# Compressing cached pages from channel-major copies, with part of a depthwise convolution on GpSimd

### What does this kernel compute?

```python
# layer 0, between two pointwise products
full = jnp.concatenate([prev, v], axis=1)                # 30 rows of history, then the tokens
c = lax.conv_general_dilated(full, w_dw[:, None, :], (1,), 'VALID', ..., feature_group_count=D_MODEL) + b_dw
n = (c - mu) * lax.rsqrt(var + EPS) * ln_g + ln_b        # mean and variance over the channels
out = jax.nn.silu(n) @ w_pw2

def compress(rows, w1, b1, w2, b2, pe):                  # once for keys, once for values
    ch = rows[:, :n16 * 16].reshape(B, n16, 16, N_KV, HEAD_DIM)
    first = jnp.einsum('bnsgd,sdh->bngh', ch, w1[:16])
    second = jnp.einsum('bnsgd,sdh->bngh', ch, w1[16:])
    z = first[:, :-1] + second[:, 1:] + (b1 + jnp.einsum('sd,sdh->h', pe, w1))
    return jax.nn.gelu(z) @ w2 + b2
```

### What does the change do?

A second copy of the cache is made on the host before the launch, with keys and values in the order that the first layer wants: for each page two halves of 128 partitions (row of the pair, head dimension) by 256 numbers. SyncE loads halves of sequences 1 to 7 page by page through plain transfers, GpSimd issues those of sequence 0; the gathers, `relay`, `turn` and the index arithmetic are gone. ScalarE and VectorE take high and low parts straight from the loaded pages, 1024 numbers of a partition at a time, for keys and values together. Results of alternate sequences use two pairs of PSUM banks. VectorE keeps the convolution of the prompt tokens of 7 of the 8 channel tiles, with up to four instructions behind each low part. GpSimd does the sample tokens of all tiles and the prompt tokens of tile 7: four instructions for each of 30 taps, two products and two sums. The copies of states to the outputs are issued ahead of that work, and the loops are unrolled.

```diff
+def compressed_cache(cache):                      # on the host
+    a = np.asarray(cache)[:, :, 0:2].reshape(NPOOL, PAGE // CS, 2, 4, 2, 2, NKV, HD)
+    return a.transpose(0, 2, 4, 7, 3, 5, 1, 6).reshape(NPOOL, 2, P, 256)
...
+        def load_half(eng, b, u, loaded):
+            for g in range(NGRP):
...
+                for k, n in enumerate(ns):
+                    eng.dma_start(STG[u][:, 4 * g + k, :, :, :].rearrange("p j c x -> p (j c x)"),
+                                  compressed[bass.ds(n, 1), u, :, :].rearrange("a p x -> p (a x)")) \
+                       .then_inc(loaded, 16)
+            def cached_halves():                  # SyncE
+                for b in range(1, NB):
+                    for u in range(2):
+                        sp.wait_ge(m["rt_ready"], KT * (b - 1) + 4 * u + 4)
+                        load_half(sp, b, u, gathered[u])
...
-                    for s in range(8):            # GpSimd
-                        pool.indirect_dma_start(
...
+            def taps_of(tap):                     # GpSimd
+                done = KT + 1 + 4 * (tap - 1)
...
+                pool.tensor_tensor(tapsS, fullS[:, :, :, tap:tap + NQ], w.broadcast_to([P, KT, NB, NQ]), ALU.mult) \
+                    .then_inc(m["tap_step"], 1)
+                pool.tensor_tensor(taps7, own[:, tap:tap + SEQ], wdw[:, tap * KT + KD:tap * KT + KT].broadcast_to([P, SEQ]),
+                                   ALU.mult).then_inc(m["tap_step"], 1)
+                pool.wait_ge(m["tap_step"], done + 1)
+                pool.tensor_tensor(csumS, csumS, taps.rearrange("p (k n) -> p k n", k=KT), ALU.add).then_inc(m["tap_step"], 1)
+                pool.wait_ge(m["tap_step"], done + 2)
+                pool.tensor_tensor(csum7, csum7, taps7, ALU.add).then_inc(m["tap_step"], 1)
...
-                        tr = pe.transpose(PS[5 + c][:, g * n:g * n + n], RL[0:n, c, g * P:g * P + P], ident[0:n, 0:n])
...
+            def cached_first(b, j):               # TensorE
+                i = KT * b + j
+                pe.wait_ge(m["rt_ready"], i + 1)
+                for c in range(2):
...
+                    for h in range(2):
+                        mm = product(cached_z(b, c), [w[:, c, KT * h + j, :] for w in w1s],
+                                     [x[:, j % 2, c, NKV * h:NKV * h + NKV * P] for x in RTs],
+                                     j == 0 and h == 0, j == KT - 1 and h == 1)
+                mm.then_inc(m["rt_used"], 1)
...
-                    act.activation(RL[0:n, c, :].rearrange("p (g s d) -> p s g d", g=NKV, s=2),
-                                   src.rearrange("p s (g d) -> p s g d", g=NKV), ACT.Copy).then_inc(m["rl_ready"], 1)
...
+            def cached_high(b, j):                # ScalarE
+                i, u = KT * b + j, j // 4
...
+                if i > 1:
+                    act.wait_ge(m["rt_used"], i - 1)
+                act.activation(RTs[0][:, j % 2, :, 0:NKV * P].rearrange("p c (n x) -> p c n x", x=32),
+                               STG[u][:, :, j % 4, :, :].rearrange("p n c x -> p c n x"), ACT.Copy).then_inc(m["rt_high"], 1)
...
+            def cached_low(b, j):                 # VectorE
+                i = KT * b + j
+                dve.wait_ge(m["rt_high"], i + 1)
+                hi, lo = [x[:, j % 2, :, 0:NKV * P].rearrange("p c (n x) -> p c n x", x=32) for x in RTs]
+                dve.tensor_tensor(lo, STG[j // 4][:, :, j % 4, :, :].rearrange("p n c x -> p c n x"), hi,
                                   ALU.subtract).then_inc(m["rt_ready"], 1)
+            def taps_of(n, upto):
+                for i in range(n, upto):
+                    tap, k = i // KD, i % KD
+                    o = csum[:, k, 0:SEQ]
+                    dve.wait_ge(m["conv_step"], i - KD + 1)
+                    dve.scalar_tensor_tensor(o, full[:, k, tap:tap + SEQ], wdw[:, tap * KT + k:tap * KT + k + 1], o,
+                                             ALU.mult, ALU.add).then_inc(m["conv_step"], 1)
+            n, last = KD, TAPS * KD
+            for b in range(NB):
+                for j in range(KT):
+                    cached_low(b, j)
+                    if n < last:
+                        taps_of(n, min(n + 4, last))
+                        n = min(n + 4, last)
+                        if n == last:
+                            dve.wait_ge(m["conv_step"], last)
+                            dve.wait_ge(m["tap_step"], KT + 1 + 4 * (TAPS - 1))
+                            dve.wait_ge(m["conv_turned"], 1)
+                            dve.tensor_reduce(stat[:, 0, :], csum[:, :, :].rearrange("p k t -> p t k"), AX_X, ALU.add) \
+                                .then_inc(m["ssum_ready"], 1)
```

More of the change, by code:

```diff
@@ L61 @@
 CREDIT = 2
+RT = NKV * P + NKV
+KD = KT - 1
 NG = 3 * NH
@@ L183, in program @@
         HF, HR = both("H", 2 * KT * T)
-        GF, GR = both("G", 14968)
+        GF, GR = both("G", 14976)
         kcT = sb("kcT", P, NB, 2, P)
@@ L188, in program @@
         vcp = sb("vcp", P, 2, P)
-        rows = sb("rows", P, 2, 6, 256)
+        rowsf, rowsR = both("rows", 2 * 6 * 256)
+        rows = area(rowsf, 0, 2, 6, 256)
         rowsS = sb("rowsS", TS, 6, 256)
@@ L257, in program @@
         fullS = full[:, :, PROMPT_W:].rearrange("p k (b r) -> p k b r", b=NB)
-        rowsf = rows[:, :, :, :].rearrange("p t c d -> p (t c d)")
         selb_kept = rowsf[:, 0:PAST]
-        convS = rowsf[0:TS, 0:D]
-        convP = rowsf[0:HIST, D:2 * D]
+        convS = HF[0:TS, 0:D]
+        convP = HF[0:HIST, D:2 * D]
         hist = rowsf[0:120, 0:2 * D].rearrange("p (h d) -> p h d", h=2)
         vr = rowsf[:, 2 * D:2 * D + 3 * P]
-        STG = [area(GF, 4720 + u * 4096, 8, 512) for u in range(2)]
+        STG = [area(GF, 4720 + u * 4096, NPAGE, 4, 2, 32) for u in range(2)]
         w1 = W[:, :, :].rearrange("p c (j h) -> p c j h", h=P)
         w1s = [area(SR, part * 4096, 2, 16, P) for part in range(2)]
-        RTs = area(HR, 0, 2, 2, 514), area(GR, 12912, 2, 2, 514)
+        RTs = area(rowsR, 0, 2, 2, RT), area(GR, 12912, 2, 2, RT)
+        taps = tmp[:, 0:2, :].rearrange("p a t -> p (a t)")[:, 0:KT * TS]
+        taps7 = tmp[:, 2, 0:SEQ]
         w1x = area(GF, 0, 2, 32, P)
@@ L349, in slabs @@
                     for u in range(2):
+                        if u and between:
+                            between()
                         for sem_, n in first[u]:
@@ L402, in sp_program @@
             sp.dma_start(const[:, rest], ins["const"][:, rest]).then_inc(m["consts_loaded"], 16)
[L403 to L407, removed]
+            sp.dma_start(ptrow[:, :], ins["page_table"].rearrange("(a b) k -> a (b k)", a=1)).then_inc(m["ptrow_loaded"], 16)
             for h in range(2):
@@ L499, in sp_program @@
             sp.wait_ge(m["y_stored"], 48)
-        CREDIT_H = 1
         def pool_program(pool):
@@ L508, in pool_program @@
             pool.memset(HF[:, 0:1], 0.0).then_inc(m["pool_step"], 1)
-            pool.wait_ge(m["idx_ready"], 1)
+            pool.wait_ge(m["ptrow_loaded"], 16)
             pool.wait_ge(m["evac_done"], OUTS_DOWN00 + CREDIT)
[L511 to L519, removed]
-                    for s in range(8):
-                        pool.indirect_dma_start(
-                            out=STG[u][:, s, :], out_offset=None, in_=pairs,
-                            in_offset=bass.IndirectOffsetOnAxis(ap=cslot[:, 8 * u + s:8 * u + s + 1], axis=0)) \
-                            .then_inc(gathered[u], 16)
-            pool.dma_start(outs[5].rearrange("b t c g d -> b (t c g d)")[:, 0:(WIN - NQ) * 512],
-                           ins["state_kv_win"].rearrange("b t c g d -> b (t c g d)")[:, NQ * 512:]) \
-                .then_inc(m["stored"], 16)
-            pool.dma_start(outs[7][0, :, 0:HIST - NQ, :], ins["state_conv"][0, :, NQ:, :]).then_inc(m["stored"], 16)
+            for u in range(2):
+                load_half(pool, 0, u, first_gathered[u])
+            pool.wait_ge(m["evac_done"], OUTS_DOWN00 + KT + CREDIT)
+            pool.wait_ge(m["hist_out"], 4)
+            pool.wait_ge(m["full_zeroed"], 1)
+            own = full[:, KD, :]
+            csum7, csumS = csum[:, KD, 0:SEQ], csum[:, :, SEQ:]
+            tapsS = taps.rearrange("p (k b r) -> p k b r", k=KT, b=NB)
+            pool.tensor_scalar(csum7, own[:, 0:SEQ], wdw[:, KD:KD + 1], vecs[:, V_BDW + KD:V_BDW + KD + 1], ALU.mult, ALU.add) \
+                .then_inc(m["tap_step"], 1)
+            for k in range(KT):
+                pool.tensor_scalar(csumS[:, k, :].rearrange("p (b r) -> p b r", b=NB), fullS[:, k, :, 0:NQ], wdw[:, k:k + 1],
+                                   vecs[:, V_BDW + k:V_BDW + k + 1], ALU.mult, ALU.add).then_inc(m["tap_step"], 1)
             pool.wait_ge(m["conv_rows"], 4)
@@ L535, in pool_program @@
                     .then_inc(m["conv_stored"], 16)
+            pool.dma_start(outs[5].rearrange("b t c g d -> b (t c g d)")[:, 0:(WIN - NQ) * 512],
```

(90 more changed lines are left out.)

141 lines of the change are left out of this document (27 added, 114 removed).

### What did one profiled run look like?

One profiled execution on the slowest core, in us unless ns is written; L12 is line 12 of the kernel. 1 busy time (PEld: TensorE's weight loads), 2 busy tenths in 40 slices (PEclk: granted clock), 3 DMA queues, 4 the chain that ended last, 5 costly groups with the idle time before them and its releaser, 6 DMA issues.

```text
span 1762.3 us, 32831 instructions
## 1 busy us (share of the span) xinstructions
PE 1678.0 (95%) x11514; PEld 1552.9 (88%) x11514; DVE 1137.5 (65%) x2157; ACT 713.9 (41%) x1103; POOL 226.5 (13%) x339
## 2 busy tenths in 40 slices
PE   6999999899999979999998999999989998999998
PEld 5999999788788768999998999999767667999997
DVE  6666556589888677665554566554776665766654
ACT  4333334355555554333333333333555543433322
POOL 0000004054444300000000000000322440000000
PEclk9999999799999979999999999999799999999999
DMA  5556567244434554554579555557216776555543
GB/s 149 151 146 171 160 168 217 72 122 126 134 106 130 208 174 120 144 155 130 148 195 191 152 147 143 139 148 168 97 49 212 252 252 158 134 143 143 144 138 107
DMA packets 376386, 266.16 MB, mean 151 GB/s; under 512 B 30879, under 2 KB 361106, under 8 KB 375008
## 3 DMA queue, kind: packets, MB, share of 16 engines
q1 hardware_dynamic: 351824, 203.40, 41.9%
q0 software_dynamic: 16224, 57.48, 10.4%
q10 hardware_dynamic: 8256, 4.19, 1.6%
HBM read 261.37 MB, written 12.64 MB: 155 GB/s over the span
## 4 chain that ended last, share of the span: by engine, by line
PE 87%; DVE 7%; DMA 2%; ACT 2%; issue 1%; SPq 1%; DVEq 0%; ACTq 0%
PE PSA L590 24%; PE PSA L591 23%; PE PSA L592 23%; PE PSA L691 3%; PE PSA L1001 3%; PE PSA L933 2%; PE PSA L961 1%; DVE S_f32r L1531 1%; PE PSA L893 1%; DMA W<-in_w_kv 1%; PE PSA L786 1%; PE PSA L902 1%; PE PSA L920 1%; ACT S_f32r L1147 1%; DVE S_f L2012 1%
## 5 line engine op out<-in xcount | busy, mean ns | idle before, releaser
L590 PE MATMUL PSA<-H_f32r,S_f32r 128*128 128x320 f32 (+1 forms) x2080 | 688.2, 331 | 23.8 <-DVE H_f32r L1671 23.2
L592 PE MATMUL PSA<-H_f32r,S_f32r 128*128 128x320 f32 (+1 forms) x2080 | 672.3, 323 | 0.0
L591 PE MATMUL PSA<-H_f32r,S_f32r 128*128 128x320 f32 x1824 | 569.6, 312 | 0.0
L1531 DVE TENSOR_TENSOR S_f32r<-W,S_f32r 128x2048 fp32r<-128x2048 f32 (+1 forms) x178 | 365.1, 2051 | 128.6 <-ACT S_f32r L1147 121.2
L590 PEld LDWEIGHTS PSA<-H_f32r,S_f32r 128*128 128x128 f32 x2080 | 397.5, 191 | 35.5 <-issue 23.2
L1147 ACT ACTIVATE S_f32r<-W 128x2048 fp32r<-128x2048 f32 (+1 forms) x178 | 305.3, 1715 | 268.3 <-PE PSA L592 226.9
L592 PEld LDWEIGHTS PSA<-H_f32r,S_f32r 128*128 128x128 f32 x2080 | 397.2, 191 | 12.0
L591 PEld LDWEIGHTS PSA<-H_f32r,S_f32r 128*128 128x128 f32 x1824 | 347.7, 191 | 0.5
L591 PE MATMUL PSA<-G_f32r,S_f32r 128*128 128x320 f32 (+1 forms) x960 | 321.0, 334 | 0.0
L1180 ACT ACTIVATE tmp<-tmp 128x320 f32<-128x320 f32 x96 | 45.3, 472 | 443.1 <-DVE tmp L1608 443.1
L590 PE MATMUL PSA<-G_f32r,S_f32r 128*128 128x320 f32 x704 | 218.3, 310 | 0.9 <-DVE S_f32r L1531 0.9
(11 more groups left out here) (255 smaller groups left out, 1562.9 us busy)
## 6 DMA issues: line engine op xcount, KB each, us to landing
W<-in_w_ff_in SPq DMA_DIRECT2D x176, 512.0 KB, 5.0
W<-in_w_ff_out SPq DMA_DIRECT2D x64, 704.0 KB, 4.7
G_f<-in_cache_kv SPq DMA_DIRECT2D x160, 128.0 KB, 2.7
G_f<-in_cache_kv POOLq DMA_DIRECT2D x96, 128.0 KB, 3.5
W<-in_w_pw SPq DMA_DIRECT2D x16, 512.0 KB, 5.3
W<-in_state_kv_win SPq DMA_DIRECT2D x8, 1024.0 KB, 6.1
out_win_sample<-in_state_kv_win POOLq DMA_DIRECT2D x1, 8064.0 KB, 9.4
W<-in_w_kv SPq DMA_DIRECT2D x6, 1024.0 KB, 5.2
```

The source lines that it names most:

```text
L590: pe.matmul(out, w[0], x[0], start=start, stop=False)
L591: pe.matmul(out, w[0], x[1], start=False, stop=False)
L592: return pe.matmul(out, w[1], x[0], start=False, stop=stop)
L1531: dve.tensor_tensor(lo, raw, hi, ALU.subtract).then_inc(m["lo_ready"], 1)
```

### How fast was the old version?

| | before |
|---|---|
| time, median of 3 runs | 1763.19 us (1763.14 to 1772.85) |
| profiled execution: span | 1762.3 us, beside 1763.19 us for the median run |
| TensorE (PE) busy | 1678.0 us, 95% |
| VectorE (DVE) busy | 1137.5 us, 65% |
| ScalarE (ACT) busy | 713.9 us, 41% |
| GpSimd (POOL) busy | 226.5 us, 13% |
| chain that ended last | PE 87%, DVE 7%, DMA 2%, ACT 2% |

### What was predicted before the run?

The prediction took TensorE to bound the stage: removed turns (56 us) and an earlier channel sum (perhaps 5 us) bring TensorE alone to about 1702 us; some 10 us of VectorE limit, hand-offs and loads make 1712 us, range 1692 to 1780.

### What happened to the run time?

Run time went up by 0.92%.

The kernel became a little slower: 1781.59 us (median of 13 runs, 1773.9 to 1791.67) against 1764.89 us before (median of 13 runs, 1760.5 to 1779.26). The ratio is 1.0092, with an interval of 1.0070 to 1.0114. The profiled execution has a span of 1788.4 us.

The account below looks back on a forecast made before the run.

Parts of the forecast that it names:

- the removed turns give 56 us: First-layer stage on TensorE: 128 steps lose the 0.44 us of their four turns, 56 us on the path that sets the end.
- TensorE alone would reach about 1702 us: Whole kernel: time if only TensorE limits the stage, with some 3.2 us per row pair including the second layer.
- perhaps 5 us for doing the sum over the channels earlier: Channel sum, 4.7 us late in the last sequence, moves into the seventh, where part hides: perhaps 5 us more gain.
- VectorE would hold its pace beside GpSimd: VectorE in the stage: a low part and four taps make 2.7 to 3.1 us per row pair, keeping up with TensorE.
- 3.4 us for a tap on GpSimd: GpSimd's convolution: a tap of 1536 columns takes an estimated 3.4 us, 30 taps about 100 us, done before the sum.
- 0.38 us for a tap on VectorE: VectorE's convolution: each of four taps per row pair takes 0.38 us or a little more.
- its strongest rival: VectorE and GpSimd hinder each other: chance 0.15 for whole instruction lengths, 0.19 for partial hindrance leaving under 1% gain.
- At full length: Each of GpSimd's 120 instructions holds up VectorE for its whole length: 100 us added, about 1800 us; chance 0.15.
- page loads would cost next to nothing: Page loads sharing queues with the early copies: only a part of some 10 us, together with VectorE and hand-offs.
- The 10 us for VectorE at its limit, hand-offs and loads: Stage: VectorE at its limit, the double buffer's hand-offs and page loads sharing queues with early copies cost some 10 us.

### Why was the prediction wrong?

The forecast was 1712 us, a clear gain; measured were 1781.59 us against 1764.89 us, a ratio of 1.0092. The main cause is that VectorE and GpSimd took turns at SBUF: as long as GpSimd did its part of the convolution (its taps), a row pair on VectorE, one low part and four taps, took 6.1 us and not the 2.7 us that VectorE alone needs. With GpSimd's taps left out the kernel took 1741.78 us, 40 us less. In the traces the stage, from ScalarE's first instruction to the last product of the first layer, lasted 274.7 us before, 289.1 us after the change, 249.0 us with GpSimd's taps left out, and 218.5 us with the page loads shared by two engines as well. What comes behind the stage took 1146 to 1162 us in the traces of the kernel before, the change and its variants, so some 15 us between two single executions need not come from the stage.

- That the removed turns give 56 us, and that TensorE alone would reach about 1702 us, was right within a few us. With GpSimd's taps left out and the page loads shared by two engines the kernel took 1704.53 us, ratio 0.9664 (0.9630 to 0.9698), and the stage was 56.2 us shorter than before; the forecast's 56 us and perhaps 5 us for doing the sum over the channels earlier make 61.
- That VectorE would hold its pace beside GpSimd was the step that failed. The forecast priced VectorE's taps from the time before the change, when GpSimd did hardly anything but issue gathers, and GpSimd's from a stretch where it had no such company; it then put the two side by side as if they ran in parallel. A tap of VectorE took a median of 1258 ns beside GpSimd and 480 ns without it. Memsets on GpSimd that were about as long (1167 ns each) and wrote more left VectorE at 480 ns and the kernel at 1738.15 us; VectorE's sums in PSUM, beside the same GpSimd instructions, left its taps at 476 ns and the kernel at 1746.36 us; and in the kernel before an instruction with one operand in PSUM and its result in SBUF kept its 0.74 us beside GpSimd's reads. So the meeting is between GpSimd's reads of SBUF and VectorE's second operand there, and the timeline shows it as nearly whole instructions in turn, 111 on VectorE and 110 on GpSimd while both had work.
- The prices of each engine alone were about right. The forecast had 3.4 us for a tap on GpSimd; the least times of its four instructions add up to 3.6 us, and beside VectorE's taps their means to 4.9 us. The 0.38 us for a tap on VectorE was a mean over instructions of 256 and of 64 columns (478 and 279 ns); this did no harm, since taps overlap and four of 256 columns take 1.58 us on the chain, but that was luck.
- The Trainium skill's page "SBUF — State Buffer", section "Who interferes with whom", states this: a VectorE instruction with two SBUF inputs contends with a GpSimd instruction that reads SBUF, not with one that only writes it, and the contention is an exclusive lock. This case's runs agree: 1258 ns beside reads, 480 ns beside memsets, 476 ns with one input in PSUM, and the instructions in turn.
- The forecast knew this as its strongest rival and gave it a chance of 0.34 in all, most of it with a part of the price. At full length it was to cost 100 us. VectorE's 210 taps and 64 low parts took 74 us more than with GpSimd's taps left out (146.1 less 87.6 us, and 93.7 less 78.3 us), so the length was of the right order; 40 us of it reached the end, since the slow pairs also hid page loads that the stage would otherwise have waited for: ScalarE waited 37.9 us for loads after the change and 72.5 us with GpSimd's taps left out. What was wrong was to hold it unlikely: the code shows on both sides how many operands lie in SBUF.
- That page loads would cost next to nothing was the second error, hidden behind the first. One engine needs 27.6 us to issue the 32 loads of a sequence, each 128 KB from an address in a register, where one gather instruction of GpSimd had moved 256 KB. Once VectorE no longer waits for GpSimd, the loads are the limit. Sharing the issue of every half of a sequence's loads between two engines, with the copy of window states in eight parts, took the kernel without GpSimd's taps from 1741.78 to 1704.53 us, 37 us, of which the traces show 30 us in the stage. With all of the convolution on VectorE, the copy in eight parts alone gained nothing that could be measured (1747.65 us against 1743.14 us), and neither did whole halves issued by two engines in turn as well (1741.01 us), since a half was still refilled by one engine while the other half ran out.
- The 10 us for VectorE at its limit, hand-offs and loads therefore measured 77 us: 40 us of turns and 37 us of loads, taken away in this order. No run shares the loads while GpSimd does its taps, so what that alone would give is not known.

A version that beats both the kernel before and the change has the whole convolution on VectorE, where the sample tokens cost 0.60 us for each of two wide instructions a tap, and every half of the pages issued by two engines: 1722.14 us, ratio 0.9775 (0.9720 to 0.9830). To move that work to GpSimd had gained nothing: VectorE at about 3.4 us a pair with all of the work is faster than at 6.1 us with most of it.

### What carries over to other kernels?

Before elementwise work moves from VectorE to GpSimd, count the operands in SBUF of what VectorE does meanwhile: where it has two, and GpSimd reads SBUF, do not lay the times side by side. Here a row pair held 2.7 us of VectorE's work and an estimated 4.5 us of GpSimd's (five instructions, a quarter of 3.6 us each), and took 6.1 us: more than the longer of the two, less than their sum. Sums in PSUM kept VectorE's taps out of it. When gathers are replaced by many small loads, price the issue and the time from a buffer's release to its refill, not the bandwidth alone; here it paid to share one buffer's loads between engines, and not to give each engine a buffer. When a change removes a limit and brings two others, the second shows only when the first is taken away, so measure with both gone.

### What did the runs show of the hardware?

- A load with its page number in a register costs SyncE 0.53 us, and reading four such numbers holds up its queue for 1.9 us from one group's last load to the next group's first; 16 loads of 128 KB take 13.8 us, while the DMA engines were busy for about half of the time (0.47 from 480 to 500 us after the change).
- While one copy of 8064 KB ran, the issue of one load on another queue took 15.67 us. With the copy in eight parts, and SyncE still issuing all loads, no issue took more than 3.6 us and the longest wait for a load fell from 20.4 to 8.5 us, but the kernel did not become measurably faster by that alone.
- Cutting GpSimd's instructions in two made the kernel faster, 1761.83 us against 1781.59 us, though GpSimd then worked until about 526 us of the span and not until 475 us. The gain lies in the stage (289.1 to 270.5 us), and not in shorter waits for loads; what makes it was not settled.
- VectorE with one operand in SBUF and one in PSUM kept its time beside GpSimd's reads of SBUF: 476 ns for a tap that writes PSUM, 0.74 us for an instruction of 512 columns that writes SBUF.
